# Order of the loads, of the scan's tails and of the sigmoid in a two-layer hybrid trunk with a mixture of experts

## The diff under test

The changes, in the order of the program:

- Modulation units: one in each of the six state steps (before: in the last four), three in each tile as before, and so two fewer in attention.
- Loads: the column parameters go ahead of the modulation pieces; router weights lie in one run of 512 bytes per partition; router weights, row parameters and bias are issued behind the first projection piece; layer 1's second projection piece is issued after the last residual sum and no longer after the last down projection.
- Routing: the affinities are transposed after two blocks (before: four) of the transposes back; ScalarE applies a sigmoid to one column ahead of its wait for the router, and the real sigmoid ahead of all eight copies; four VectorE steps on `baseE` move from the assignment to the computation of rows.
- Scan: GpSimd makes the skip product of a tile before the next tile's head, and its power for a tile inside that head. VectorE does the tile's tail before the next tile's head, and the gating that needs GpSimd's power behind it. ScalarE copies a tile's modulation rows after the square.

```diff
@@ -418,15 +418,15 @@
...
-            return len(STATE_STEPS) - 2 + 3 * len(tiles(l - 1))
+            return len(STATE_STEPS) + 3 * len(tiles(l - 1))
...
-            ns, na = len(STATE_STEPS) - 2, len(att_units(l - 1))
+            ns, na = len(STATE_STEPS), len(att_units(l - 1))
             per_point = 1
...
             if step == "state":
-                return range(n - 2, n - 1) if n >= 2 else range(0)
+                return range(n, n + 1)
             if step == "tile":
@@ -607,18 +607,17 @@
...
             sp.dma_start(condT[:, :, :], ins["condT"]).then_inc(S("ld_cond"), 16)
+            for l in range(DEPTH):
+                sp.dma_start(colp[:, l, :], ins["colp"][l]).then_inc(S("ld_colp"), 16)
...
             def load_rest():
-                sp.dma_start(rw[:, 1:KD + 1, :], ins["router_w"].rearrange("(k p) e -> p k e", p=P)).then_inc(S("ld_rw"), 16)
+                sp.dma_start(rw[:, 1:KD + 1, :], ins["router_w"].rearrange("p (k e) -> p k e", k=KD)).then_inc(S("ld_rw"), 16)
                 rbt = ins["router_b"]
                 sp.dma_start(rb[:, :], bass.AP(rbt.tensor, 0, [[0, P], [1, NE]])).then_inc(S("ld_rb"), 16)
-
-                for l in range(DEPTH):
-                    sp.dma_start(colp[:, l, :], ins["colp"][l]).then_inc(S("ld_colp"), 16)
@@ -649,14 +648,14 @@
...
                     if l > 0 and m == 1:
-                        sp.wait_ge(S("dn_pe"), (first + R) * NE)
+                        sp.wait_ge(S("h_end"), summed(l - 1, first, R))
                     load_static(piece)
...
                         load_tokens()
-                    if l == 0 and m == len(STREAMS[0]) - 1:
+                    if l == 0 and m == len(STREAMS[0]):
                         load_rest()
@@ -1109,7 +1108,7 @@
...
                 for k in range(KD):
-                    if k == 4:
+                    if k == 2:
                         turn_affinities(l)
@@ -1392,13 +1391,12 @@
...
                         decays(n + 1)
-                        for point in (0, 1):
-                            mod_rows(l + 1, mod_at(l + 1, "tile", n + 1, point))
                     act.wait_ge(S("yz_dve"), upto("yz_dve", l, n + 1))
...
                     if n + 1 < len(ts):
-                        mod_rows(l + 1, mod_at(l + 1, "tile", n + 1, 2))
+                        for point in range(3):
+                            mod_rows(l + 1, mod_at(l + 1, "tile", n + 1, point))
@@ -1429,6 +1427,7 @@
...
                 ts = tiles(l)
+                A(nsum[:, 0:1], ONE[:, 0:1], ACT.Sigmoid)
                 act.wait_ge(S("rt_pe"), upto("rt_pe", l, 1))
@@ -1440,9 +1439,8 @@
...
                 act.wait_ge(S("f_tr"), upto("f_tr", l, KD))
+                sigmoids(l)
                 for k in range(KD):
-                    if k == 4:
-                        sigmoids(l)
                     act.wait_ge(S("turn_pe"), upto("turn_pe", l, k + 1))
@@ -1784,6 +1782,14 @@
...
                                 ).then_inc(S("gn_ms"), 1)
+
+            def scan_gate(l, n):
+
+                t = tiles(l)[n]
+                y2s = ssd(line(y2), HD)
+                four = lambda v: v.rearrange("p g (h c) -> p g h c", h=2)
+                yr = four(ret(line(y), HD))
+                var = heads(stat2[:, 16:20], 2)
                 dve.wait_ge(S("gn_rs"), upto("gn_rs", l, n + 1))
@@ -1798,9 +1804,10 @@
...
                     scan_sum(l, n)
+                    scan_tail(l, n)
                     if n + 1 < len(tiles(l)):
                         scan_head(l, n + 1)
-                    scan_tail(l, n)
+                    scan_gate(l, n)
@@ -1944,11 +1951,6 @@
...
                 i.then_inc(S("order_dve"), 1)
-                link(V.tensor_scalar(baseE, rank, float(plan.big), None, ALU.min))
-                link(V.scalar_tensor_tensor(baseE, rank, float(plan.wide), baseE, ALU.min, ALU.add))
-                link(V.scalar_tensor_tensor(baseE, rank, 2.0, baseE, ALU.mult, ALU.add))
-                link(V.tensor_scalar(baseE, baseE, 32.0, None, ALU.mult))
-
                 link(V.tensor_scalar(pl, heads(ps[:, 3, 0:NE * T], T), 4096.0, None, ALU.add))
@@ -2008,7 +2010,7 @@
...
-                    STEPS = 18
+                    STEPS = 22
                     counted = [0]
@@ -2019,6 +2021,10 @@
...
                     pl, pk, tm, rm = (v[:, t0:NT, :] for v in (place, pick, tmp16, rowM))
+                    step(V.tensor_scalar(baseE, rank, float(plan.big), None, ALU.min))
+                    step(V.scalar_tensor_tensor(baseE, rank, float(plan.wide), baseE, ALU.min, ALU.add))
+                    step(V.scalar_tensor_tensor(baseE, rank, 2.0, baseE, ALU.mult, ALU.add))
+                    step(V.tensor_scalar(baseE, baseE, 32.0, None, ALU.mult))
                     base = repeat(baseE, T)
@@ -2157,6 +2163,8 @@
...
                                 ).then_inc(S("v_pool"), 1)
+                if n > 0:
+                    scan_tail(l, n - 1)
                 pool.wait_ge(S("sl_dve"), upto("sl_dve", l, n + 1))
@@ -2165,13 +2173,15 @@
...
-            def scan_tail(l, n):
+            def skip_part(l, n):
                 t = tiles(l)[n]
...
                                 spread2(heads(rowp[:, R_D:R_D + SSD_H], 2), HD), ALU.mult).then_inc(S("dx_pool"), 1)
+
+            def scan_tail(l, n):
                 pool.wait_ge(S("gn_ms"), upto("gn_ms", l, n + 1))
@@ -2247,9 +2257,11 @@
...
                 for n in range(len(ts)):
+                    skip_part(l, n)
                     if n + 1 < len(ts):
                         scan_head(l, n + 1)
-                    scan_tail(l, n)
+                    else:
+                        scan_tail(l, n)
                 for m, group in enumerate(norm_groups(ts)):
@@ -2282,6 +2294,7 @@
...
     a["x"], a["ctx"] = a["x"][0], a["ctx"][0]
+    a["router_w"] = _lines(a["router_w"])
     for k in ("w_gate", "w_up", "w_down"):
...
     for k, n in (("w_mod", N_MOD), ("w_out", N_OUT)):
```

## What the kernel has to compute

```python
for layer in range(DEPTH):
    mod = silu(c) @ w_mod[layer] + b_mod[layer]          # 1024 -> 6144, for latents and for the context
    a = modulate(rmsnorm(h, norm_mix[layer]), shift_a, scale_a)
    u = a @ w_in[layer]                                  # q, k, v, gates, dt of three head groups
    ret = retention_group(u)                             # both directions, chunks of 128 tokens
    ssd = ssd_group(u)                                   # conv, both directions, D * x, silu(z), rmsnorm
    na = na_group(u)                                     # window attention plus context keys
    h = h + g_a * (concat(ret, ssd, na) @ w_out[layer])
    f = modulate(rmsnorm(h, norm_ffn[layer]), shift_f, scale_f)
    h = h + g_f * moe_ffn(f)

def moe_ffn(t):
    aff = sigmoid(t @ router_w)                          # 16 experts in 4 groups
    # best group by its top-2 biased sum, top-2 experts inside it, weights normalised
    for e in range(16):
        out += gates[:, e] * ((silu(t @ w_gate[e]) * (t @ w_up[e])) @ w_down[e])
```

## The kernel as it stood

| what | value |
|---|---|
| time, median of 3 runs | 1344.81 us |
| the profiled execution's own time | 1351.46 us |
| its span | 1349.6 us |
| TensorE busy (PE) | 1164.1 us, 86% |
| VectorE busy (DVE) | 393.3 us, 29% |
| ScalarE busy (ACT) | 219.4 us, 16% |
| GpSimd busy (POOL) | 132.1 us, 10% |
| mean granted TensorE clock | 0.931 |
| HBM traffic | 240 GB/s over the span |
| chain that ended last | PE 78%, DMA 10%, DVE 6%, ACT 2% |

### Profiler output for the unedited kernel

The page is one execution under the profiler, slowest core; times in us unless marked ns, Lnnn a source line. Parts: engine busy times, 40 slices in busy tenths (PEclk is TensorE's granted clock), DMA queues, the critical chain, the costliest instruction groups (busy, mean ns, idle before and its releaser), DMA issues.

```text
span 1349.6 us, 17646 instructions
## 1 busy us (share of the span) xinstructions
PE 1164.1 (86%) x7340; PEld 659.3 (49%) x7340; DVE 393.3 (29%) x748; ACT 219.4 (16%) x414; POOL 132.1 (10%) x118
## 2 busy tenths in 40 slices
PE   3899998899999389999999099998999389999772
PEld 1444444676644245644563055645764264655440
DVE  0131113765422631212111522125632521111002
ACT  2120221112211311010110212121121211101000
POOL 0002201540000000000000200112200000000001
PEclk8899998979999789999999589998999689999997
DMA  9321114633461389999996621226437389999994
GB/s 356 143 97 62 64 62 172 234 125 130 168 264 36 152 301 361 408 426 429 425 426 233 205 85 63 98 90 244 162 133 303 156 345 384 417 426 427 427 428 156
DMA packets 35695, 324.63 MB, mean 241 GB/s; under 512 B 6304, under 2 KB 7328, under 8 KB 17952
## 3 DMA queue, kind: packets, MB, share of 16 engines
q1 hardware_dynamic: 23328, 292.03, 54.0%
q0 software_dynamic: 4896, 17.83, 3.6%
q10 hardware_dynamic: 7392, 13.64, 2.8%
HBM read 308.79 MB, written 14.69 MB: 240 GB/s over the span
## 4 chain that ended last, share of the span: by engine, by line
PE 78%; DMA 10%; DVE 6%; ACT 2%; issue 1%; POOL 1%; SPq 0%; ACTq 0%; DVEq 0%; POOLq 0%
PE ps L829 14%; PE ps L1171 13%; PE ps L1200 6%; PE ps L1073 6%; PE ps L816 6%; PE ps L1174 4%; PE ps L762 3%; DMA tokA<-in_w_gate 3%; DMA tokA<-in_w_down 3%; PE ps L1177 2%; PE ps L986 2%; PE ps L1209 2%; DMA ring<-in_w_mod 2%; PE ps L1148 2%; PE ps L747 2%; PE ps L1002 2%
## 5 line engine op out<-in xcount | busy, mean ns | idle before, releaser
L829 PE MATMUL ps<-ring,featT 128*128 128x512 f32 (+1 forms) x480 | 186.9, 550 | 0.0
L829 PEld LDWEIGHTS ps<-ring,featT 128*128 128x128 f32 x480 | 90.7, 190 | 92.3 <-issue 89.9
L1171 PE MATMUL ps<-arena 128*64 128x256 f32 x896 | 106.1, 391 | 9.9 <-DMA arena<-in_w_up 5.0
L1999 DVE TENSOR_TENSOR arena<-arena,ps 128x256 f32<-128x256 f32 (+2 forms) x32 | 15.6, 487 | 262.9 <-PE ps L1171 137.7
L1171 PEld LDWEIGHTS ps<-arena 128*64 128x64 f32 x896 | 65.9, 140 | 48.0 <-issue 17.2
L1073 PE MATMUL ps<-ring,featT 128*128 128x512 f32 x192 | 82.7, 592 | 0.0
L816 PE MATMUL ps<-featT,ring 128*128 128x512 f32 (+1 forms) x192 | 80.5, 577 | 2.3 <-ACT featT L1290 2.3
L2007 DVE COPY arena<-ps 128x512 f32<-128x512 f32 (+2 forms) x32 | 26.4, 825 | 152.2 <-PE ps L1200 75.4
L1473 ACT ACTIVATE arena<-ps 128x256 f32<-128x256 f32 (+2 forms) x32 | 14.0, 438 | 319.4 <-PE ps L1171 147.8
L2195 POOL DMA_INDIRECT arena<-ffn_rows,slot_i x22 | 21.9, 996 | 420.1 <-DVE slot_i L1991 420.1
L1174 PE MATMUL ps<-arena 128*128 128x512 f32 x128 | 58.1, 609 | 2.3 <-ACT arena L1466 2.3
(11 more groups left out here) (297 smaller groups left out, 1588.4 us busy)
## 6 DMA issues: line engine op xcount, KB each, us to landing
ring<-in_w_mod SPq DMA_DIRECT2D x21, 2048.0 KB, 8.1
arena<-in_w_up SPq DMA_DIRECT2D x20, 2048.0 KB, 18.2
arena<-in_w_gate SPq DMA_DIRECT2D x16, 2048.0 KB, 18.4
ring<-in_w_down SPq DMA_DIRECT2D x12, 2048.0 KB, 15.9
arena<-in_w_down SPq DMA_DIRECT2D x12, 2048.0 KB, 19.4
ring<-in_w_in SPq DMA_DIRECT2D x10, 2048.0 KB, 8.0
ring<-in_w_gate SPq DMA_DIRECT2D x8, 2048.0 KB, 19.0
ring<-in_w_out SPq DMA_DIRECT2D x4, 2048.0 KB, 8.2
```

The source lines that it names most:

```text
L829: o = mm(bank[:, lo:hi], featT[:, k, P * i:P * i + P], W[:, k, lo:hi], start=k == 0, stop=k == KD - 1)
L1171: o = mm(ps[64 * half:64 * half + 64, m, 0:256], X_[:, k, at:at + SMALL_CAP], W[:, k, 256 * half:256 * half + 256], start=k == 0, stop=k = ...
```

## Expected

Bounds: engine hand-offs in both scans, one serial chain in routing, weight traffic in the experts. Units 3 + scan 5 + routing 6 + store 4 = 18 us, so 1344.8 - 18 = 1327 us, range 1315 to 1340 (8 in 10).

## On the chip

The kernel now needs 1.1% less time.

The changed kernel takes 1332.45 us, the median of four runs (1329.0 to 1332.71); the kernel before, run beside it, takes 1346.46 us (1342.87 to 1352.27). The ratio is 0.9886 with a 95% interval of 0.9846 to 0.9926: 14 us or 1.1% faster. The two profiled executions lie further apart than the medians, 1349.6 and 1327.2 us in span, so their traces show 22 us of difference, some of it particular to the one execution.

What follows compares the result with a forecast made beforehand.

Steps and rivals of the forecast that it cites:

- Routing: Routing of both layers: sigmoid no longer behind four copies, table load ahead, four steps moved out; 3 us a layer, 6 us.
- The expert stages pass on what comes before them: Expert stages of both layers: bound by weight traffic, which starts with what precedes it, so time saved ahead passes through.
- The store between the layers: End of layer 0's experts: layer 1's second piece stays away from the last expert store, 7.49 us beside it; 4 us.
- Layer 0's scan: Layer 0's scan: early skip product lets VectorE finish tails in idle time; 5 of 11.5 us from wait and half clock.
- The modulation units in the state steps: First two state steps of each layer: units fill TensorE's gaps and leave attention; 1.5 us a layer, 3 us for both.
- The head of the kernel: Head of the kernel: row parameters and router weights trade places with loads nothing in the chain waits for; 0.
- strongest way to the other side: States and scan: units outrun their loads, TensorE stalls, clock falls, held copies stall it again; 1350 us; slower by over 1%: 0.04.

## Looking back

### Why the prediction was right

The prediction was 1327 us, in a range of 1315 to 1340; measured were 1332.45 us, 14 us below the kernel before where 18 were forecast. The time fell because four stretches that the end depends on were shortened. None of the four dominates: the routing 6.0 us in the trace, the way from the last expert store to layer 1 5.3 us, layer 0's scan 4.4 us, the moved modulation units some 3 us. That is about 19 us by the stages of one execution each. The measured 14 us have an interval of 10 to 21, so whether the time fell by less than the stages say is open.

Each of the four was put back alone. With the old routing the kernel took 1337.3 us, with the load beside the store 1336.2, with the old scan order 1336.3, with the old units 1340.7 and 1342.4, each beside a kernel before of 1349.1 us. The kernel before was 1346.5 us beside the changed kernel's 1332.45, so some 3 us of each difference lie between the groups of runs, and no part stands clear of the noise in the whole time. The effects are shown by the lengths of the stages, one execution of each kernel, and not by these whole times.

- Routing, forecast 6 us: the sigmoid no longer stands behind four copies, its table is loaded ahead, four small steps are taken later. It measured 3.4 us in layer 0 (27.2 to 23.8) and 2.6 us in layer 1 (23.5 to 20.9), and with the old routing put back alone layer 0's was 27.2 us again. In layer 0 2.1 us of it lie ahead of the first VectorE step and not the 3.3 us of the copies and the table load, as TensorE's transposes of 1.8 us stand there now, in place of these and of a copy of 0.6. The table load took 1.28 us in the chain; the page "ScalarE: Activation LUTs" of the Trainium skill, section "What ACT_TABLE_LOAD costs", gives about 1283 ns, and the trace agrees.
- The expert stages pass on what comes before them: right within 1.6 us. They took 265.8 to 267.4 us in layer 0 whatever stood ahead.
- The store between the layers, forecast 4 us: keeping layer 1's second 2 MB piece away from it took it from 7.49 to 2.43 us, and the stretch from the store to layer 1's first product from 42.7 to 37.4 us. With the load put back beside it alone the store took 7.54 us. The term was 1 us small.
- Layer 0's scan, forecast 5 us of the 11.5 that the wait and the half clock behind it could give: measured 4.4 us (72.2 to 67.8). The wait of 3.5 us went and one of up to 1.7 us for VectorE's decay product came, and the clock stood near its lower level for about 12 us and not 20. So 1.5 us came from the waits and 2.9 us from TensorE's busy time (68.6 to 65.7 us), in which it did the same products at a higher mean clock. With the old order put back alone the scan took 72.3 us; five kernels with the new order show 66.2 to 70.4 us and three with VectorE's old order 72.2 to 73.0. Short stalls remained, as the forecast had it: from one tile's scores to the next VectorE worked 16.5 us without a pause (248.9 to 265.3), where TensorE's tile at full clock took 14.4. One reason in this step was too broad: the forecast put the early skip product first, and with the product early but VectorE's tail still behind the next tile's head the scan took 73.0 us. The product only makes the reordering possible; by the timelines the gain is VectorE's tail in its 5.4 us of idle time, which let the sum that TensorE's third tile waits for begin 31.4 us into the scan and not 36.3.
- The modulation units in the state steps, forecast 3 us "if the weights come in time": they did not quite. The part that attention loses was under-counted, two units of 1.4 us are 2.8 us a layer, 5.6 us and not 3. Against it stands a new wait for the third 2 MB piece of modulation weights, 1.8 us in layer 0 and 2.9 us in layer 1. The states of both layers together took 35.3 and 35.4 us in the two kernels with four units in them, and 36.7 to 39.7 us in the six kernels with six. By the stages the net is 1.2 to 4.3 us, near the forecast by luck: two errors cancel. The whole moved by more: with the units put back alone two executions lay 7.6 us below the kernel before, where the changed kernel lies 14. Of these 6.4 us the stages give 1.2 to 4.3 to the units; the rest goes with lower clock in the profiled one, and whether the units cause it is open. The prediction's strongest way to the other side was that the units outrun their loads, TensorE stalls in the states, its clock falls for longer, and copies held back stall it again, to 1350 us. The first step of that is real and small in size. The clock in layer 0's states stood at 1.00, and no wait for the copies is in the scan of the changed kernel.
- The head of the kernel, forecast 0: with the old load order put back alone the kernel took 1331.66 us, where the kernel before took 1351.5. Layer 0's states began at 212.2 us, inside the 209.8 to 214.3 us of the kernels with the new order.

The 22 us between the two traces are more than the 14 us between the medians. Some of the surplus can be pointed at: the head's modulation products at half clock in the profiled execution of before (2.2 us at the first state), and the end of its layer 0 attention at half clock (2.7 of the 5.5 us that attention lost; two kernels with the new units show 70.6 and 70.7 us there for the same reason, three 67.3, and one 68.7 with a shorter such stretch).

### What to carry to other kernels

Look for the engine that is idle ahead of the product that everything waits for, and put there the work it now does behind it; check first who feeds that work, since the feeder has to move too. When filler work is moved earlier, move the loads that feed it or count them: here the units had used up the pieces in the ring of two before the third piece of 2 MB had landed, and of 5.6 us of gain 1.3 to 4.4 went into longer states. When single parts are worth less than the spread of whole times, leave one part out at a time and compare stages, with the stages that the edit does not touch as the measure of chance.

### What the runs showed that was not expected

- Short waits are followed by stretches at the lower clock that last much longer than they do: a wait of 3.5 us is followed by some 20 us near 1.2 GHz, although TensorE is busy all through them (19.00 of 19.00 us at 0.53 with the old scan order put back). With waits of at most 1.7 us there were still 12 us at 0.50.
- The same piece of program meets these stretches in one kernel and not in another that does not differ there. Layer 0's projection took 166.0 us in two kernels and 167.8 to 168.2 in six, and a stretch in the last part of its attention ran at half clock in three kernels of eight, with a shorter one in a fourth. Such steps of 2 to 3 us are as large as the parts of this change.
- A 2 MB load beside a store of 128 KB delayed the store by 5.1 us, twice as much again as the store takes without it.
